# Latent projections, half of the values' projection and half of the output projection inside the attention steps of a two-block transformer's first mixer

### Which function is being tuned?

```python
def causal_block_attention(q, k, v, log_forget_cum=None):      # 8 heads, query blocks of 128
    s = einsum('bqhd,bkhd->bhqk', q_i, k) * scale
    if has_decay: s = s + d_queries - d_keys                   # cumulated log forget gates
    s = where(key_pos <= q_pos, s, -inf)
    return einsum('bhqk,bkhd->bqhd', softmax(s), v)

def hybrid_mixer(xn, positions, w_in, b_f, q_norm, w_uq, kv_norm, w_ukv, fox_out_norm, mla_out_norm, w_o):
    fq, fk, fv, f_logit, c_q, c_kv, k_rope = split(xn @ w_in)  # 512, 512, 512, 8, 256, 128, 32 columns
    log_f_cum = cumsum(log_sigmoid(f_logit + b_f))
    fox = rms_norm(causal_block_attention(fq, fk, fv, log_f_cum), fox_out_norm)      # 8 heads of 64
    q = rms_norm(c_q, q_norm) @ w_uq                           # 8 heads of 64 + 32, the 32 rotated
    kv = rms_norm(c_kv, kv_norm) @ w_ukv                       # k_nope 64 and v 64 a head
    k = concat(k_nope, rotary(k_rope))
    mla = rms_norm(causal_block_attention(q, k, v), mla_out_norm)                    # 8 heads of 64
    return concat(fox, mla) @ w_o                              # 1024 x 1024

def first_block(...):
    for l in range(2):
        h = h + hybrid_mixer(rms_norm(h, attn_norm[l]), ...)
        h = h + hierarchical_moe(rms_norm(h, ffn_norm[l]), ...)   # 32 experts, all their weights are read
    return rms_norm(h, final_norm)
# a second model of two layers follows; the change doesn't touch it
```

### Which lines change?

The order of the slabs changes (w_uq comes ahead of the second half of the values' columns). On TensorE the query projection `queries`, the values' second slab, the `keys` and the `latent_values` move from ahead of the attention into steps 0 to 3. The output projection is cut along its contraction: `output_half(0)` takes the fox half of the features for each of the four column groups, in step 6, in step 7, ahead of the last values and behind them; `output_half(1)` takes the latent half once the attention is normed. Each half has a PSUM bank of its own and is added to x by VectorE, so there are eight additions in place of four. The experts' slots are assigned anew, since other ring buffers come free first. Lines where only a call gets a new argument or a helper an offset are left out.

```diff
@@ -59,6 +59,7 @@
 SLOTS_E = 12
+MIXER_SLABS = 14
 STAGES = 3
@@ -111,9 +112,10 @@
         cols("w_in", l, t0 + 256, TAIL - 256)
-        for a in (WIDTH, WIDTH + 256, 0, 256, 2 * WIDTH, 2 * WIDTH + 256):
+        for a in (WIDTH, WIDTH + 256, 0, 256, 2 * WIDTH):
             cols("w_in", l, a, 256)
         cols("w_uq", l, 0, 768, 2)
+        cols("w_in", l, 2 * WIDTH + 256, 256)
         cols("w_ukv", l, 0, 1024, 1)
@@ -206,14 +208,24 @@
-        def expert_slot(n):
+        def slab_of(l, n):
             i = n % SLOTS_E
-            if i < SLABS:
-                return slabs[:, i, :]
-            return (part(r3, 2048, SLAB), part(r3, 4096, SLAB), part(r3, 6144, SLAB), part(r2, 4096, SLAB),
-                    part(r3, 0, SLAB), xs.rearrange("p t d -> p (t d)"))[i - SLABS]
+            if i in (0, 1):
+                return ((l + 1) * MIXER_SLABS - 6 + i) % SLABS
+            if 6 <= i < 10:
+                return ((l + 1) * MIXER_SLABS - 10 + i) % SLABS
+            return None
+        def expert_slot(l, n):
+            i = n % SLOTS_E
+            if slab_of(l, n) is not None:
+                return slabs[:, slab_of(l, n), :]
+            return {2: part(r3, 2048, SLAB), 3: part(r3, 4096, SLAB), 4: part(r3, 6144, SLAB), 5: part(r2, 4096, SLAB),
+                    10: part(r3, 0, SLAB), 11: xs.rearrange("p t d -> p (t d)")}[i]
...
@@ -507,7 +519,31 @@
-            def attention(heads, vals, fill, before=lambda g: None):
+            def output_slabs():
+                q = nslab.up(4) - 4
+                first = len(slab_halves)
+                for i in range(2):
+                    for n in range(4):
+                        raw = slabs[:, (q + n) % SLABS, :].rearrange("p (k n) -> p k n", k=KD)
+                        slab_halves.append([q + n, raw[:, i * KD // 2:(i + 1) * KD // 2, :], None])
+                for n in range(4):
+                    slab_read.append((lo_ready, first + 4 + n + 1))
+            def output_half(i):
+                w = half_weights(KD // 2, 256)
+                bank = bank_v()
+                for t in range(TT):
+                    for k in range(KD // 2):
+                        last = mm3(bank[:, t * 256:(t + 1) * 256],
+                                   both(xT, ALL, i * KD // 2 + k, slice(t * P, (t + 1) * P)), both(w, ALL, k, ALL),
+                                   t == 0 and k == 0, k == KD // 2 - 1)
+                last.then_inc(v_full, 1)
+                done(v_full, nv.n)
+            def attention(heads, vals, fill, before=lambda g: None, new_values=(), late=lambda: None):
@@ -536,6 +572,8 @@
                     val, dv, share = vals[s]
+                    if g in new_values:
+                        pe.wait_ge(v_ready, n_v.up())
                     pe.wait_ge(pt_ready, n_pt.up())
@@ -559,6 +597,7 @@
                         values(g - 1)
+                late()
                 values(len(STEPS) - 1)
@@ -596,8 +635,7 @@
                     features(a_full)
-                for _ in range(2):
-                    tokens()
+                tokens()
@@ -628,54 +666,82 @@
                 pe.wait_ge(xT_dve, n_xv.up())
-                w = slab(2, 768)
-                for pair in range(HEADS // 2):
-                    bank = bank_a()
-                    for i in range(2):
...
+                def queries():
+                    w = slab(2, 768)
+                    for pair in range(HEADS // 2):
+                        bank = bank_a()
+                        for i in range(2):
+                            h = 2 * pair + i
+                            for k in range(2):
+                                last = mm(bank[0:MLA_QK, i * SEQ:(i + 1) * SEQ], w[:, k, h * MLA_QK:(h + 1) * MLA_QK],
+                                          cT[:, k, :], start=(k == 0), stop=(k == 1))
+                        last.then_inc(a_full, 1)
+                    read(a_full, na.n)
+                def keys():
+                    w = slab(1, 1024)
+                    for pair in range(HEADS // 2):
+                        bank = bank_a()
+                        for i in range(2):
+                            h = 2 * pair + i
+                            last = mm(bank[0:HD, i * SEQ:(i + 1) * SEQ], w[:, 0, h * P:h * P + HD], cT[:, 2, :],
+                                      start=True, stop=True)
+                        last.then_inc(a_full, 1)
+                    return w
+                def latent_values(w):
+                    for t in range(TT):
+                        bank = bank_v()
+                        last = mm(bank.rearrange("p (h d) -> p h d", h=HEADS), cT[:, 2, t * P:(t + 1) * P],
+                                  w[:, 0, :].rearrange("p (h d) -> p h d", h=HEADS)[:, :, HD:P], start=True, stop=True)
+                        last.then_inc(v_full, 1)
+                    read(v_full, nv.n)
+                def swap(pair):
                     bank = bank_v()
...
-                pe.wait_ge(v_ready, n_v.up())
-                def swaps(g):
-                    if g < 2:
-                        for pair in (2 * g, 2 * g + 1):
-                            bank = bank_v()
-                            mm(bank[0:MLA_QK, :], turn1[0:MLA_QK, :], qM[0:MLA_QK, 2 * pair:2 * pair + 2, :],
-                               start=True, stop=True).then_inc(v_full, 1)
-                    if g == 1:
+                    mm(bank[0:MLA_QK, :], turn1[0:MLA_QK, :], qM[0:MLA_QK, 2 * pair:2 * pair + 2, :],
+                       start=True, stop=True).then_inc(v_full, 1)
+                latent = {}
+                def fill(g):
+                    if g == 0:
                         bank = bank_v()
...
                            start=True, stop=True).then_inc(v_full, 1)
+                        queries()
+                        pe.wait_ge(qk_raw, n_raw.up(2))
+                        swap(0)
+                        swap(1)
+                    if g == 1:
+                        pe.wait_ge(qk_raw, n_raw.up(2))
+                        swap(2)
+                        swap(3)
+                        tokens()
+                    if g == 2:
+                        latent["w"] = keys()
+                    if g == 3:
+                        latent_values(latent["w"])
+                        output_slabs()
+                    if g == 6:
+                        turn_split(oc, KD // 2)
+                        output_half(0)
+                    if g == 7:
+                        output_half(0)
...
                         pe.wait_ge(qk_ready, n_qk.up())
+                        pe.wait_ge(qk_raw, n_raw.up(2))
                 attention([head_views(qT, kT), lambda h: (qM[0:MLA_QK, h, :], kM[0:MLA_QK, h, :])],
-                          [(v1, HD, 1), (vM, HD, 1)], swaps, rotated)
-                turn_split(oc, KD)
+                          [(v1, HD, 1), (vM, HD, 1)], fill, rotated, (0, 1, 4), lambda: output_half(0))
+                output_half(0)
+                turn_split(oc, KD // 2, KD // 2)
                 for _ in range(4):
-                    tokens()
+                    output_half(1)
...
@@ -1036,8 +1102,7 @@
                                                     HD ** -0.5).then_inc(a_free, 1))
-                for _ in range(2):
-                    slab_evac()
+                slab_evac()
@@ -1049,19 +1114,32 @@
                 act.wait_ge(rope_ready, 2)
-                for pair in range(HEADS // 2):
-                    nc.scalar.mul(qM[0:MLA_QK, 2 * pair:2 * pair + 2, :], two(bank_a())[0:MLA_QK],
-                                  MLA_QK ** -0.5).then_inc(qk_raw, 1)
-                    act.drain().then_inc(a_free, 1)
-                for pair in range(HEADS // 2):
-                    nc.scalar.copy(kM[0:HD, 2 * pair:2 * pair + 2, :], two(bank_a())[0:HD]).then_inc(a_free, 1)
-                act.drain().then_inc(qk_raw, 2)
-                attention(lambda g: None)
-                begin(4)
-                turned_hi(KD, lambda k: vec("fox_out_norm", 4 * l + k) if k < 4 else vec("mla_out_norm", 4 * l + k - 4))
-                for _ in range(4):
-                    slab_evac()
+                first = 2 * nslab.n + 2
+                def fill(g):
+                    if g == 0:
+                        for pair in range(HEADS // 2):
+                            nc.scalar.mul(qM[0:MLA_QK, 2 * pair:2 * pair + 2, :], two(bank_a())[0:MLA_QK],
+                                          MLA_QK ** -0.5).then_inc(qk_raw, 1)
+                            act.drain().then_inc(a_free, 1)
+                    if g == 1:
+                        slab_evac()
+                    if g == 2:
+                        for pair in range(HEADS // 2):
+                            nc.scalar.copy(kM[0:HD, 2 * pair:2 * pair + 2, :], two(bank_a())[0:HD]).then_inc(a_free, 1)
+                        act.drain().then_inc(qk_raw, 2)
+                    if g == 3:
+                        split(first + STAGES)
+                    if g == 6:
```

(120 more changed lines are left out.)

### What does the profiler show before the change?

One profiled execution on the slowest core, in us unless ns is written; L12 is line 12 of the kernel. 1 busy time (PEld: TensorE's weight loads), 2 busy tenths in 40 slices (PEclk: granted clock), 3 DMA queues, 4 the chain that ended last, 5 costly groups with the idle time before them and its releaser, 6 DMA issues.

```text
span 2003.0 us, 29372 instructions
## 1 busy us (share of the span) xinstructions
PE 1678.8 (84%) x11444; PEld 1388.0 (69%) x11444; DVE 732.0 (37%) x1557; ACT 678.7 (34%) x1147; POOL 795.7 (40%) x332
## 2 busy tenths in 40 slices
PE   5986788787987697777989888798969898779896
PEld 5876544345967543443988877797869788779885
DVE  4364311103454411003594333413338734432143
ACT  3342111112343211111436643354433465325442
POOL 3303000002403000001874547587847644548784
PEclk9968799998977799998999979899979998879998
DMA  6202499994302399995442225354524422244450
GB/s 233 95 1 110 192 421 422 422 422 187 111 0 91 162 415 422 422 422 236 169 169 106 105 85 210 111 177 166 190 104 170 147 105 106 86 178 174 163 189 22
DMA packets 55905, 386.55 MB, mean 193 GB/s; under 512 B 6256, under 2 KB 7664, under 8 KB 10480
## 3 DMA queue, kind: packets, MB, share of 16 engines
q1 hardware_dynamic: 55792, 385.01, 49.4%
HBM read 383.94 MB, written 1.05 MB: 192 GB/s over the span
## 4 chain that ended last, share of the span: by engine, by line
PE 57%; DMA 16%; DVE 11%; PEld 4%; issue 4%; DVEq 3%; ACT 3%; POOL 1%; SPq 1%; PEldq 0%; ACTq 0%
DMA r<-in_w_up 15%; PE ps_a L462 7%; PE ps_a L463 7%; PE ps_a L464 7%; PE ps_v L462 6%; PE ps_v L463 5%; PE ps_v L464 5%; PE ps_a L763 5%; PE ps_o L548 3%; DVE ps_o L1700 2%; PE ps_o L788 1%; PE ps_v L813 1%; PEld ps_v L462 1%; PEld ps_v L463 1%; PEld ps_v L464 1%
## 5 line engine op out<-in xcount | busy, mean ns | idle before, releaser
L1846 POOL TENSOR_TENSOR w_lo<-slabs,w_hi 128x1024 fp32r<-128x1024 f32 x328 | 795.5, 2433 | 1183.9 <-ACT w_hi L942 1182.5
L942 ACT CAST w_hi<-slabs 128x1024 fp32r<-128x1024 f32 x328 | 341.1, 1044 | 412.0 <-PE ps_v L464 284.9
L462 PE MATMUL ps_a<-xT_hi,w_hi 128*128 128x256 f32 (+1 forms) x1360 | 394.4, 290 | 12.2 <-DVEq L1278 6.5
L463 PE MATMUL ps_a<-xT_lo,w_hi 128*128 128x256 f32 (+1 forms) x1360 | 388.6, 286 | 0.0
L464 PE MATMUL ps_a<-xT_hi,w_lo 128*128 128x256 f32 (+1 forms) x1360 | 388.2, 285 | 0.0
L462 PEld LDWEIGHTS ps_a<-xT_hi,w_hi 128*128 128x128 f32 (+1 forms) x1360 | 264.7, 195 | 18.3 <-DVEq L1278 8.1
L462 PE MATMUL ps_v<-w_hi,xT_hi 128*128 128x256 f32 (+2 forms) x768 | 251.5, 327 | 30.6 <-DVE xT_lo L1283 22.9
L463 PEld LDWEIGHTS ps_a<-xT_lo,w_hi 128*128 128x128 f32 (+1 forms) x1360 | 264.6, 195 | 2.1 <-issue 2.0
L464 PEld LDWEIGHTS ps_a<-xT_hi,w_lo 128*128 128x128 f32 (+1 forms) x1360 | 264.5, 194 | 0.0
L463 PE MATMUL ps_v<-w_lo,xT_hi 128*128 128x256 f32 (+2 forms) x768 | 249.8, 325 | 0.0
L464 PE MATMUL ps_v<-w_hi,xT_lo 128*128 128x256 f32 (+2 forms) x768 | 249.4, 325 | 0.0
(11 more groups left out here) (257 smaller groups left out, 2407.6 us busy)
## 6 DMA issues: line engine op xcount, KB each, us to landing
slabs<-in_weights SPq DMA_DIRECT2D x162, 1024.0 KB, 4.8
slabs<-in_w_gate SPq DMA_DIRECT2D x40, 1024.0 KB, 20.0
slabs<-in_w_up SPq DMA_DIRECT2D x40, 1024.0 KB, 22.1
r<-in_w_down SPq DMA_DIRECT2D x40, 1024.0 KB, 25.4
r<-in_w_gate SPq DMA_DIRECT2D x24, 1024.0 KB, 22.9
r<-in_w_up SPq DMA_DIRECT2D x16, 1024.0 KB, 24.9
slabs<-in_w_down SPq DMA_DIRECT2D x16, 1024.0 KB, 18.1
xs<-in_w_up SPq DMA_DIRECT2D x8, 1024.0 KB, 26.0
```

The costliest lines, as they stand in the source:

```text
L462: mm(o, w[0], y[0], start=start, stop=False, skip_group_check=True)
L463: mm(o, w[0], y[1], start=False, stop=False, skip_group_check=True)
L942: nc.scalar.copy(w_hi[:, j % STAGES, 0:n].rearrange("p (k n) -> p k n", n=src.shape[2]), src).then_inc(hi_ready, 1)
L1846: nc.gpsimd.tensor_tensor(lo, src, hi.bitcast(F32), ALU.subtract).then_inc(lo_ready, 1)
```

### What were the times without the change?

| | before |
|---|---|
| median of 3 runs | 2006.34 us (2004.54 to 2006.44) |
| the profiled execution's own time | 2004.81 us |
| its span in the trace | 2003.0 us |
| TensorE matmul busy | 1678.8 us (84%) |
| TensorE weight load busy | 1388.0 us (69%) |
| VectorE busy | 732.0 us (37%) |
| ScalarE busy | 678.7 us (34%) |
| GpSimd busy | 795.7 us (40%) |
| mean granted TensorE clock | 0.908 |
| transfers | 386.55 MB, mean 193 GB/s |

### What was predicted before the run?

The prediction took each mixer to be bound by chains of waits, not summed work: 35 - 22 + 8 = 21 us a layer, 42 us for two, giving 1964 us, 8 times in 10 between 1938 and 1992.

### Did it help?

Change in run time: -0.42%.

The kernel with the change takes 1994.06 us (median of 14 runs, 1990.45 to 1998.98), the kernel before 2004.08 us beside it (14 runs, 1998.50 to 2006.48). The ratio is 0.9958, with a 95% interval of 0.9946 to 0.9969: faster by 0.42%, 8.4 us (10.0 us between the medians), where 42 us were forecast. The time lies just above the range.

What follows compares the result with a forecast made beforehand.

Steps and rivals of the forecast that it cites:

- What was taken out: Around the attention: latent projections 13.3 us, values' slab 5.5, half the output projection 13, half the turn 3.5; 35 us a layer.
- would move as a block: Mixture behind the mixer: bound by transfers running from its first experts on, neither lengthened nor shortened by the new slot order.
- What came back: Inside the attention: the steps grow by 22 us a layer, since little of the moved work fits whole into idle time.
- a better clock: Attention and after: denser TensorE loses its clock later, winning back 8 of 40 us at 0.5 to 0.64.
- 16.4 idle us of TensorE: Inside layer 0's attention: idle time that could take moved work, 9.4 us in one gap while VectorE finishes the norm.
- nothing else in flight: Latent projections ahead of the attention: 13.3 us in which TensorE hardly pauses and no other work runs.
- the hold-up by the queries: Step 0: queries delay it, as ScalarE reads their banks only after two steps' exponentials; no size of its own.
- The danger named in the forecast: Attention steps: half clock, fills ahead of transposes and values, added VectorE additions; over 35 us a layer, 2014 us; slower 0.07.

### Why was the prediction wrong?

**What was taken out was sized well.** The forecast took 35 us a layer out around the attention: the latent projections, one values' slab, half of the output projection and half of the turn. The trace of layer 0 shows 19.4 us ahead of the first scores and 13.9 us behind the gap, 33.3 us. That the mixture, bound by its transfers, would move as a block held too: its waits are the same, 7.7 us earlier.

**What came back was mis-sized; this is the step that failed.** The forecast let the attention grow by 22 us less 8 us for a better clock, 14 us. It grew by 26.7 us in layer 0: the steps by 28.8 us (51.3 to 80.1), less 2.1 us in the gap behind them. The forecast counted on 16.4 idle us of TensorE to take in the work. Of these, 9.4 lay in that gap, where the change placed one of four half products, and 7.0 inside the steps. The steps' idle time did not shrink, it grew to 13.0 us, and TensorE's busy time there grew by 22.8 us (44.3 to 67.1). This is the main cause of the small win: of the 33.3 us taken out, 28.8 were paid again inside the steps. With the latent projections and the values' slab alone moved in, TensorE's busy time up to the transposes of step 3 rose by 16.7 us, the stretch by 16.5 us, and the idle time stayed (5.9 to 5.7 us).

**Why the idle time didn't shrink.** The moved work did run where TensorE had waited: the longest old wait, 3.1 us ahead of the transposes of step 3, is gone. But it brought waits of its own. Of the 13.0 idle us, 9.3 stand right ahead of moved matmuls: 3.8 for the low half of the turned fox features and 0.8 inside that turn, 2.4 and 1.1 for ScalarE to read the banks of the first keys and the first queries, 1.2 for VectorE to free a bank. Another 2.6 stand behind moved roundings of ScalarE. The forecast had nothing else in flight beside the projections ahead of the attention, but in those 13.3 us ScalarE was busy for 5.96 us and VectorE for 2.77; their part of the work moved into the steps too. The forecast named the hold-up by the queries and gave it no number of its own. It isn't a matter of the order within the step alone: with the same work behind the transposes and values of its step the kernel took 0.9964 of the time before, against 0.9958. No run moves the matmuls without their hand-offs, so how much idle time could be filled that way is open.

**The clock: the direction was right for one half of the change, and the other half took it back.** The forecast won 8 us a layer from a denser TensorE. With only the latent part in the steps the granted clock stayed at 1.00 through step 5, where it had been 0.50, and the steps from the transposes of step 3 on went from 30.9 to 25.6 us: 5.3 us won, and the kernel at 0.9951 of the time before, as fast as the whole change. Up to the scores of step 7 the win was 10.0 us; of these 4.7 us went into a longer wait of step 6's transposes for ScalarE's exponentials (1.06 to 5.72 us). In the whole change ScalarE rounds three half slabs of output weights (2.92 us) ahead of the copies of step 3; TensorE pauses for 2.64 us, its clock falls to 0.50, and steps 4 and 5 take 13.9 us in place of 7.2. Three copies by ScalarE at that place whose results nothing reads, without any of the output's work, made the same fall (1.00 to 0.51) and brought the kernel with the latent part alone from 0.9951 to 1.0009 of the time before. The Trainium skill, "TensorE: Matmul & The Clock Gate", section "What's actually happening", has it that half speed is the default state and activity releases it. By that page a busier TensorE keeps full speed, and the trace agrees: 1.00 through step 5 with the latent part moved in, 0.50 behind the pause.

**The output half won nothing on top of the latent one, and there is more than one cause.** With the output projection put back behind the attention, the kernel was as fast (0.9951) as with half of it in the steps (0.9958). With that half alone in the steps, the kernel won 0.26%. With ScalarE's three roundings moved behind its copies of steps 3, 4 and 5 the pause was gone and the scores of step 7 ended 9.5 us earlier, but step 6 took 8.6 of them (the kernel came to 0.9943, not clear of 0.9958): its transposes stood behind a turn that waited for VectorE's norm, for ScalarE and for the low half, 12.0 us of waits in all, and behind matmuls at half clock, 5.3 us of them the first half product. With nothing of the output ahead of those transposes they started 7.8 and not 19.5 us behind the scores, the steps were 10.7 us shorter, and the gap 7.8 us longer; the kernel came to 0.9922, and those 7.8 us ahead of the transposes were a wait for exponentials. With only the four half products moved into the gap it came to 0.9930. So the placement was worth a few us a layer, and each wait that was taken away uncovered the next.

**The gap is not free either.** In the kernel with nothing of the output ahead of the transposes of steps 6 and 7, all four half products stood in the gap, and it took 15.2 us and not 7.4. GpSimd must make the low half of their weights, and three small operations of VectorE, which is on the chain there, took 1.57, 2.30 and 2.26 us where the like take 0.17 to 0.18: 5.6 us lost, and each ended within 0.04 us of the end of a GpSimd operation. With the turn left in step 6 and the four half products in the gap, two such operations took 2.22 and 2.28 us, again ending with GpSimd's. The Trainium skill, "SBUF — State Buffer", section "SBUF: two separate sides", says that GpSimd and certain forms of VectorE's instructions (two inputs in SBUF among them) share a pair of ports, which the one that starts first holds for its whole length. By that rule the later one waits to the end of the other, and this trace agrees. No run here takes GpSimd's work away from the gap, so the cost is read, not isolated. The rest of what the gap grew by, and how fast step 6 could be with the turn elsewhere, are left open.

The danger named in the forecast, TensorE's work in order ahead of each step's transposes and a clock at half, did come true in part: the steps grew by 28.8 us, short of the over 35 us it named for a slower kernel.

### What carries over to other kernels?

Idle time of an engine inside a loop of short hand-offs is not room by itself: work moved there that needs hand-offs of its own (a bank read by ScalarE, a low half from VectorE) brings new waits for the ones it fills. Count it as paid in full, unless its waits can be placed too, and look for room where the engine has one long gap, after asking what the other engines do in that gap. When work moves, the small preparations for it move as well (here 2.9 us of rounding on ScalarE), and where they stand in the helper's list can cost more than the work itself (2.9 us of copies cost some 6 us a layer), by the pause and the clock that falls behind it. Changes that each win alone need not add up; time the parts apart.

### What was not expected of the hardware?

- A single pause of 2.64 us in an otherwise busy stretch was followed by clock 0.50 for all of the next 14 us, in which TensorE was busy for 13.99 us. A pause of 2.41 us one step earlier in the same layer left it at 1.00; at the same place in layer 1 a pause of 2.40 us was followed by a short fall (0.79 over 8 us). Behind the fall the same instructions took 13.7 to 13.9 us in place of 7.2.
- Operations of VectorE on 128 x 16 elements, normally 0.17 us, took up to 2.30 us beside GpSimd's 128 x 1024 subtractions of 2.4 us. Before the change the gap had two operations drawn out like that (2.15 and 1.40 us where 0.69 and 0.17 are usual, 2.7 us lost); in the change only one (1.32 us for 0.69), and the difference, 2.1 us, is what the gap shrank by.
